# First key-weight tile loaded and rounded in two column halves, nine opening steps, and GpSimd adds ahead of LayerNorm's channel sums

### What does this kernel compute?

```python
def layernorm(x, g, b):
    mu = jnp.mean(xf, axis=-1, keepdims=True)
    var = jnp.mean(jnp.square(xf - mu), axis=-1, keepdims=True)
    y = (xf - mu) * lax.rsqrt(var + EPS)
    return (y * g + b)
...
def conformer_conv(a, gate, dw_w, dw_b, ln_g, ln_b, pw_w, pw_b):
    u = a * jax.nn.sigmoid(gate)
    u = causal_dwconv(u, dw_w, dw_b)                 # 31 taps, 256 channels
    u = jax.nn.silu(layernorm(u, ln_g, ln_b))
    return u @ pw_w + pw_b
...
h = rmsnorm(x, norm1_g[l])
proj = h @ w_in[l]                                   # 1024 x 1024 by 1024 x 2304
c_a, c_g, p_in, q, k, v = jnp.split(proj, split_at, axis=-1)
```

### What was edited?

The first weight tile is loaded in two column halves, with token tile 0 between them; ScalarE and VectorE split each half by itself, so high and low parts of weights are counted one higher from then on. TensorE runs nine opening steps instead of fourteen, then the three products of the first two column slices from the first half, then those of the last two slices. GpSimd adds the two channel halves (and later the two halves of the squares) in SBUF, and TensorE multiplies the one result with the tile of ones.

```diff
--- before.py
+++ after.py
@@ -61,7 +61,8 @@
 
 OWN_GATE, OWN_A, OWN_POOL, OWN_Q, NOWN = 0, 2, 4, 6, 10
 OWN_SLOTS = 6
-WARM_STEPS = 14
+WARM_STEPS = 9
+HALF = D_ATTN // 2
 W_RING = 3
 W_SLOTS = W_RING + 2
 ROW_STEP = 3
@@ -221,7 +222,7 @@
         names = """x_high x_low w_high w_low k_step k_ready k_read k_high k_low q_high q_low
             squared var_ready root_ready rstd_ready ones_rounded diag_ready row_ready row_read ones_set own_scaled own_ready own_read sig_done u_done halo_set conv_ready
             pool_mean job_ready z_ready z_read stick_done tr_ready tr_read at_zero
-            ln_centred ln_squared ln_scaled ln_affine swish_done
+            ln_centred ln_folded ln_squared ln_scaled ln_affine swish_done
             rows_used x1_ready x1_added x1g_done x1_squared sum2_set x1_high x1_low sum2_ready var2_ready root2_ready rstd2_ready
             col_ready col_set gate_ready gate_read taps_done gelu_done val_high val_low val_ready val_scaled
             valT_ready inner_done inner_high inner_low down_high down_low down_done
@@ -233,7 +234,7 @@
         y_done = [sem(f"y_done{h}") for h in range(2)]
         dma = {}
         for name, slots in (("vecs", 1), ("consts", 1), ("gains", 1), ("small", 2), ("x", X_SLOTS),
-                            ("wk", KT), ("wv", W_SLOTS), ("xn", TT), ("own", OWN_SLOTS), ("wout", KT),
+                            ("wk", KT), ("wk_first", 1), ("wv", W_SLOTS), ("xn", TT), ("own", OWN_SLOTS), ("wout", KT),
                             ("gate", TT), ("val", 2), ("down", 4), ("xo", 1), ("fg", 1), ("y", 2)):
             dma[name] = [sem(f"{name}_loaded{n}") for n in range(slots)]
 
@@ -376,7 +377,7 @@
                     load("wk", k, weight_rows(k), io["wk"][k])
                     return
                 if k >= KT + W_SLOTS:
-                    sp.wait_ge(s["w_low"], k - W_SLOTS + 1)
+                    sp.wait_ge(s["w_low"], k - W_SLOTS + 2)
                 load("wv", (k - KT) % W_SLOTS, weight_rows(k), io["wv"][k - KT])
 
             def load_x(n):
@@ -398,11 +399,13 @@
                     sp.wait_ge(s["own_ready"], j - OWN_SLOTS + 1)
                 load("own", j % OWN_SLOTS, own_w[:, j % OWN_SLOTS], io["own_w"][j])
 
-            for k in range(KT):
+            load("wk_first", 0, wk_raw[:, 0, 0:HALF], io["wk"][0][:, 0:HALF])
+            load_x(0)
+            load("wk", 0, wk_raw[:, 0, HALF:], io["wk"][0][:, HALF:])
+            load_x(KT)
+            for k in range(1, KT):
                 load_weights(k)
                 load_x(k)
-                if k == 0:
-                    load_x(KT)
             load("consts", 0, consts[:], io["consts"])
             for n in range(KT + 1, 2 * KT):
                 if n >= 2 * KT - 2:
@@ -411,7 +414,7 @@
             for t in range(2, TT):
                 load_rows(t)
             load("vecs", 0, vecs[:], io["vecs"])
-            sp.wait_ge(s["w_low"], KT)
+            sp.wait_ge(s["w_low"], KT + 1)
             for j in range(W_SLOTS):
                 load_own(j)
                 load_weights(KT + j)
@@ -439,7 +442,7 @@
                 load("down", f % 4, down_rows(f), io["down_w"][f])
 
 
-            sp.wait_ge(s["w_low"], 2 * KT)
+            sp.wait_ge(s["w_low"], 2 * KT + 1)
             load("xo", 0, xo[:], io["xT"][:, :, S - EXT:].rearrange("k p t -> p k t"))
             for t in range(TT - 2):
                 sp.wait_ge(s["job_ready"], JOB[f"V{t}"] + 1)
@@ -547,8 +550,13 @@
             mean(upper, 1, win_b)
 
 
+            pool.wait_ge(s["conv_ready"], 2)
+            tt(sum2[:], acc[:, 0, 0, :], acc[:, 1, 0, :], ALU.add).then_inc(s["ln_folded"], 1)
             pool.wait_ge(s["z_ready"], HEADS)
             nc.gpsimd.memset(aT[:, :, TT - 1, 0:HALO], 0.0).then_inc(s["at_zero"], 1)
+
+            pool.wait_ge(s["ln_squared"], 2)
+            tt(var2[:], ln_sq[:, 0, :], ln_sq[:, 1, :], ALU.add).then_inc(s["ln_folded"], 1)
 
             for b in range(KT // 2):
                 pool.wait_ge(s["x1_added"], b + 1)
@@ -577,15 +585,21 @@
             pe.wait_ge(s["ones_set"], 2)
             for _ in range(WARM_STEPS):
                 mm(bank[7][:, 0:P], ones[:], ones[:], start=True, stop=True)
+            pe.wait_ge(s["w_high"], 1)
             pe.wait_ge(s["x_high"], 1)
-            for c in range(PAIRS):
+            for c in range(PAIRS // 2):
                 key_product(0, 0, c, 0, 0)
+            pe.wait_ge(s["w_low"], 1)
+            for c in range(PAIRS // 2):
+                key_product(0, 0, c, 1, 0)
+            pe.wait_ge(s["x_low"], 1)
+            for c in range(PAIRS // 2):
+                key_product(0, 0, c, 0, 1)
             for k in range(KT):
-                pe.wait_ge(s["w_low"], k + 1)
+                pe.wait_ge(s["w_low"], k + 2)
                 pe.wait_ge(s["x_low"], X_POS[k] + 1)
-                for c in range(PAIRS):
-                    if k > 0:
-                        key_product(0, k, c, 0, 0)
+                for c in range(PAIRS // 2 if k == 0 else 0, PAIRS):
+                    key_product(0, k, c, 0, 0)
                     key_product(0, k, c, 0, 1)
                     ins = key_product(0, k, c, 1, 0)
                     if k == KT - 1:
@@ -641,7 +655,7 @@
 
                 name = f"V{t}"
                 if t == 0:
-                    pe.wait_ge(s["w_low"], 2 * KT)
+                    pe.wait_ge(s["w_low"], 2 * KT + 1)
                     pe.wait_ge(s["own_read"], 6)
                 wait_job_read(pe, name)
                 for k in range(KT):
@@ -698,9 +712,7 @@
             def channel_sums(name, src):
 
                 wait_side_bank(pe, name)
-                for i in range(2):
-                    ins = mm(side_bank(name), ones[:], src(i), start=(i == 0), stop=(i == 1))
-                ins.then_inc(side_ready[name], 1)
+                mm(side_bank(name), ones[:], src, start=True, stop=True).then_inc(side_ready[name], 1)
 
             def pool_maps(i):
                 wait_side_bank(pe, f"POOL{i}")
@@ -752,12 +764,12 @@
             pool_maps(0)
             halo_scores()
             transposes(6)
-            pe.wait_ge(s["conv_ready"], 2)
-            channel_sums("LN_SUM", lambda i: acc[:, i, 0, :])
+            pe.wait_ge(s["ln_folded"], 1)
+            channel_sums("LN_SUM", sum2[:])
             values(6, lambda: transposes(7))
             pool_maps(1)
-            pe.wait_ge(s["ln_squared"], 2)
-            channel_sums("LN_VAR", lambda i: ln_sq[:, i, :])
+            pe.wait_ge(s["ln_folded"], 2)
+            channel_sums("LN_VAR", var2[:])
             values(7, lambda: transposes(HEADS))
 
             def mix_rows(n):
@@ -922,8 +934,13 @@
             act.dma_start(gains[:], io["gains"]).then_inc(dma["gains"][0], 16)
             act.wait_ge(s["ones_set"], 1)
             warm_up(ACT.Sqrt)
+            act.wait_ge(dma["wk_first"][0], 16)
+            A(w_hi[:, 0, 0:HALF], wk_raw[:, 0, 0:HALF], ACT.Copy).then_inc(s["w_high"], 1)
             act.wait_ge(dma["gains"][0], 16)
-            for n in X_ORDER:
+            x_high(0)
+            act.wait_ge(dma["wk"][0], 16)
+            A(w_hi[:, 0, HALF:], wk_raw[:, 0, HALF:], ACT.Copy).then_inc(s["w_high"], 1)
+            for n in X_ORDER[1:]:
                 if n < KT:
                     w_high(n)
                 x_high(n)
@@ -1149,7 +1166,7 @@
             tsc, stt, tt = nc.vector.tensor_scalar, nc.vector.scalar_tensor_tensor, nc.vector.tensor_tensor
 
             def w_low(k):
-                dve.wait_ge(s["w_high"], k + 1)
+                dve.wait_ge(s["w_high"], k + 2)
                 tt(w_lo[:, k % KT, :], weight_rows(k), w_hi[:, k % KT, :].bitcast(F32),
                    ALU.subtract).then_inc(s["w_low"], 1)
 
@@ -1169,8 +1186,15 @@
                 own.done(tt(t, t, v, ALU.mult))
                 return stt(dst, t, 1.5, r, ALU.add, ALU.mult)
 
+            dve.wait_ge(s["w_high"], 1)
+            tt(w_lo[:, 0, 0:HALF], wk_raw[:, 0, 0:HALF], w_hi[:, 0, 0:HALF].bitcast(F32),
+               ALU.subtract).then_inc(s["w_low"], 1)
             dve.wait_ge(dma["gains"][0], 16)
-            for n in X_ORDER:
+            x_low(0)
+            dve.wait_ge(s["w_high"], 2)
+            tt(w_lo[:, 0, HALF:], wk_raw[:, 0, HALF:], w_hi[:, 0, HALF:].bitcast(F32),
+               ALU.subtract).then_inc(s["w_low"], 1)
+            for n in X_ORDER[1:]:
                 if n < KT:
                     w_low(n)
                 x_low(n)
```

### Where does the old version spend its time?

The page is one execution under the profiler, slowest core; times in us unless marked ns, Lnnn a source line. Parts: engine busy times, 40 slices in busy tenths (PEclk is TensorE's granted clock), DMA queues, the critical chain, the costliest instruction groups (busy, mean ns, idle before and its releaser), DMA issues.

```text
span 270.1 us, 4207 instructions; the slowest of 8 cores (266.6 to 270.1 us)
## 1 busy us (share of the span) xinstructions
PE 261.5 (97%) x1658; PEld 228.0 (84%) x1658; DVE 184.3 (68%) x318; ACT 141.4 (52%) x224; POOL 28.2 (10%) x44
## 2 busy tenths in 40 slices
PE   8799999999999999999999999999999999999991
PEld 7688888899977787878889999889889988999980
DVE  1676333696889999995200358598786986878863
ACT  3766284626016566748530554391764367446733
POOL 1104210358071000000000030000000000000000
PEclk9799999999999999999999999999999999999998
DMA  5999999959402524118999589918999999993002
GB/s 122 312 247 283 308 319 311 336 128 334 150 5 75 155 78 143 47 46 274 305 338 330 151 214 338 319 73 234 302 355 299 329 315 358 313 305 149 2 0 78
DMA packets 19043, 59.29 MB, mean 220 GB/s; under 512 B 2000, under 2 KB 4432, under 8 KB 18384
## 3 DMA queue, kind: packets, MB, share of 16 engines
q1 hardware_dynamic: 18736, 58.75, 69.2%
q10 hardware_dynamic: 288, 0.27, 0.3%
HBM read 58.49 MB, written 0.52 MB: 219 GB/s over the span
## 4 chain that ended last, share of the span: by engine, by line
PE 95%; DMA 2%; ACT 1%; issue 0%; DVE 0%; SPq 0%; DVEq 0%; ACTq 0%
PE psum L566 39%; PE psum L572 17%; PE psum L806 15%; PE psum L636 7%; PE psum L775 6%; PE psum L694 3%; PE psum L735 3%; PE psum L668 2%; DMA x_raw<-in_xT 2%; PE psum L835 1%; PE psum L680 1%; PE psum L717 0%; PE psum L604 0%; PE psum L702 0%; PE psum L871 0%; PE psum L671 0%
## 5 line engine op out<-in xcount | busy, mean ns | idle before, releaser
L1294 DVE TENSOR_TENSOR val_lo<-val_raw,val_hi 128x1024 fp32r<-128x1024 f32 (+1 forms) x24 | 26.0, 1131 | 25.7 <-ACT val_hi L1059 25.7
L806 PE MATMUL psum<-x1g,gate_w 128*128 128x130 f32 x352 | 41.3, 275 | 0.0
L806 PEld LDWEIGHTS psum<-x1g,gate_w 128*128 128x128 f32 x352 | 40.6, 191 | 0.4
L572 PE MATMUL psum<-x_hi,w_hi 128*128 128x512 f32 x64 | 25.1, 401 | 1.8 <-ACT x_hi L910 1.8
L566 PE MATMUL psum<-w_hi,x_hi 128*128 128x512 f32 x64 | 26.1, 408 | 0.0
L572 PE MATMUL psum<-x_lo,w_hi 128*128 128x512 f32 x64 | 25.6, 401 | 0.0
L572 PE MATMUL psum<-x_hi,w_lo 128*128 128x512 f32 x64 | 25.5, 398 | 0.0
L566 PE MATMUL psum<-w_hi,x_lo 128*128 128x512 f32 x64 | 25.1, 392 | 0.0
L566 PE MATMUL psum<-w_lo,x_hi 128*128 128x512 f32 x64 | 25.0, 390 | 0.0
L1059 ACT ACTIVATE val_hi<-val_raw 128x1024 fp32r<-128x1024 f32 (+1 forms) x24 | 21.6, 978 | 0.0
L1160 DVE SCALAR_TENSOR_TENSOR x_lo<-x_raw,gains,x_hi 128x512 fp32r<-128x512 f32 x16 | 12.5, 795 | 11.6 <-ACT x_hi L910 11.6
(11 more groups left out here) (174 smaller groups left out, 511.0 us busy)
## 6 DMA issues: line engine op xcount, KB each, us to landing
gate_w<-in_gate_w SPq DMA_DIRECT2D x22, 512.0 KB, 9.6
val_raw<-in_val_w SPq DMA_DIRECT2D x5, 2048.0 KB, 14.0
own_w<-in_own_w SPq DMA_DIRECT2D x10, 512.0 KB, 14.8
down_raw_a<-in_down_w SPq DMA_DIRECT2D x10, 512.0 KB, 6.5
down_raw_b<-in_down_w SPq DMA_DIRECT2D x10, 512.0 KB, 7.5
x_raw<-in_xT SPq DMA_DIRECT2D x16, 256.0 KB, 8.0
wk_raw<-in_wk SPq DMA_DIRECT2D x8, 256.0 KB, 8.0
xn_a<-in_xn SPq DMA_DIRECT2D x4, 512.0 KB, 8.9
```

The source lines that it names most:

```text
L572: return mm(bank[PAIRS * h + c].rearrange("p (t n) -> p t n", n=P), (w_hi, w_lo)[a][:, k, c * P:(c + 1) * P], (x_hi, x_lo)[b][:, HT * h:HT ...
L806: ins = mm(bank[4 + m % 2][:, i * 256:i * 256 + EXT], gate_w[:, (f + i) % TT, k, :], x1g[:, k, :], start=(k == 0 and i == 0), stop=(k == K ...
L1294: tt(val_lo[:, k, 0:n], val_raw[:, g % 2, k, 0:n], val_hi[:, k, 0:n].bitcast(F32), ALU.subtract).then_inc(s["val_low"], 1)
```

### How long did it take before?

| | |
|---|---|
| Time, median of 3 (lowest to highest) | 270.17 us (269.81 to 272.15) |
| The profiled execution's own time | 271.92 us |
| Span of the slowest core (core 7); of cores 0 to 6 | 270.1 us; 266.6, 267.7, 267.0, 268.4, 268.2, 268.3, 267.1 us |
| Mean granted TensorE clock, core 7; cores 0 to 6 | 0.990; 0.993 to 0.999 |
| Busy on core 7: TensorE, VectorE, ScalarE, GpSimd | 97%, 68%, 52%, 10% |
| TensorE idle between 6.45 and 8.30 us | cores 0, 2, 5, 6: none; 1: 0.98; 3: 1.23; 4: 1.24; 7: 1.84 us |
| Chain that ended last, core 7 | TensorE 95%, DMA 2%, ScalarE 1% |

### What was expected?

TensorE was taken to set the end from its first key product on. From 270.17 us, 0.8 us of earlier start and 0.3 us in LayerNorm gave 269.1; allowing for a clock penalty, 269.2 us was predicted, range 267.9 to 271.3.

### Faster or slower?

Slower: a run takes 0.51% more time than it did.

The changed kernel takes 272.39 us (271.57 to 273.8, 15 runs) beside 270.61 us (269.81 to 272.35, 15 runs) of the kernel before, measured together. The ratio of the two is 1.0051 with a 95% interval of 1.0029 to 1.0072: slower by about half a per cent, where 269.2 us in a range of 267.9 to 271.3 was forecast. Slow executions, in which the clock of a die or a core was lower, are left out of every ratio here.

A forecast was written before the change was run, and what follows sets the result against it.

The forecast's parts named there:

- the clock loss: First key products on late cores: after pauses over 2 us the clock falls, 1.8 us lost, 270.9 us; two chances in five.
- 0.8 us of earlier start: Opening: fewer steps and a smaller load ahead of the token tile start the slowest core's key products 0.8 us earlier.
- early cores gain from fewer steps: Opening on TensorE: nine steps remove ten of 28 passes, about 1.9 us, which frees the early cores.
- 128 KB less ahead of the token tile: Opening loads on late cores: 128 KB instead of 256 KB ahead of the token tile, 0.5 us at about 250 GB/s.
- TensorE bounds the opening stretch: From the first key product TensorE works almost without a break, so a gain there reaches the end unless data run short.
- LayerNorm's term: LayerNorm's two sums: half of each 0.37 us sum of four passes goes, 0.4 us at most, 0.3 taken.
- GpSimd's adds hidden: Ahead of LayerNorm's sums: GpSimd's add has from 117.65 to 122.86 us and hides; the squares end some 3 us early.

### Why was the prediction wrong?

**The main cause.** The change is slower because nine opening steps end at 4.90 to 5.24 us, 1.55 to 3.52 us before the first token tile lets the key products begin, and TensorE then runs those products at its lower clock level (0.35 to 0.44 us for each of the first twelve on the eight cores, where 0.24 is the full pace). On four cores the clock had not risen before the products (first rise at 9.84 to 13.30 us), on the other four it rose about when the steps ended (4.40 to 5.37 us) and fell again at 7.82 to 8.78 us, within 0.5 us of the first product's start. The kernel before with nine steps in place of fourteen, and nothing else, took 271.84 us (four runs) beside 269.96, ratio 1.0068 (1.0046 to 1.009); the changed kernel with fourteen steps again took 269.77 us beside the same 269.96. The whole change made 272.39 us of 270.61. One constant accounts for the loss.

**The loss by the trace.** In the mean of the eight cores the span rose from 267.9 to 269.4 us. The first product started 0.48 us later (7.31 to 7.79 us), and the stretch from it to the end grew by 1.0 us (260.6 to 261.6 us), although LayerNorm's part of that stretch shrank by 0.4. So the lower clock took about 1.4 us more; all eight cores had it, where in the kernel before one core had it (0.37 us a product) and seven ran at 0.24. With fourteen steps in the changed kernel the same stretch was 259.9 us, some 1.6 us shorter. The 0.48 us of later start is not shown to belong to the change: with the same loads and fourteen steps the first product started at 7.05 us.

**The step that failed: how likely the clock loss is.** The prediction left the clock loss out of its sum. It named one, a clock that falls after a longer pause, as its other outcome and gave it two chances in five, with a price of 1.8 us. The size was nearly right: 1.9 us with the nine steps alone. The chance was wrong, as the products ran slowly on all eight cores. It was read from one late core whose pause was 1.84 us, as a risk for late cores only. But the forecast itself had taken away 1.9 us of steps and moved the token tile by only 0.5 us, so by its own terms the pauses of the four late cores, 1.2 to 1.8 us, had to grow by 1.4 us to 2.6 us and more, past what had cost that core its clock; and one such core sets the time. The likeliest case should have held the penalty.

It also overlooked a second sign, which was in the profile of the kernel before: the opening steps' passes take 421 ns at first, and the first shorter one is the 18th to the 27th of 28. Eighteen passes end about where the clock rises, or before it. On five of the eight cores of the changed kernel no pass was shorter than 420 ns, so the clock had not risen when the pause began. On four of these it rose only after 2.8 to 5.7 us of products, and there no pause took a higher clock away: the forecast's mechanism, a clock that falls after a long pause, fits the other four cores. The Trainium skill, in TensorE: Matmul & The Clock Gate, Part 1, puts it this way: "the default state is throttled, and activity releases the throttle". The trace agrees: in the kernel before, with fourteen steps, every core's passes fell from 421 to 274 or 275 ns while the steps ran.

**Which matters more, the pause or too few steps.** With the nine steps held back so that the products followed them without a pause, the first twelve products took 0.261 us each in the mean, against 0.381. On the five cores whose steps had ended at the lower level it was 0.25 to 0.31 us, as the clock rose 0.4 to 1.9 us after the first product's start. So it is the pause behind short steps that made the loss long. Its length alone doesn't decide, though: in the kernel before with nine steps one core ran at 0.24 us a product after 1.89 us of pause, and another at 0.38 after 0.75 us. The clock changes on record show the difference: on the first the clock rose at 5.82 us, inside the pause, on the second only at 9.72 us, well after its first product at 5.99. In all seven profiled executions the clock fell near the first product on seven cores, each after a pause of 1.84 us or more, and on none after a pause of up to 1.66 us. What sets the moment of the rise was not settled.

**The second failure: 0.8 us of earlier start.** The prediction let early cores gain from fewer steps and late ones from 128 KB less ahead of the token tile. Early cores did start earlier where the tile was there (in the kernel before with nine steps four cores started at 5.6 to 6.0 us, where its earliest had been 6.11), but the time is the slowest core's. And the half tile brought nothing: the token tile reached ScalarE at 6.92, 6.16, 6.24 and 6.44 us in the mean of the four kernels with halves, and at 6.12, 5.68 and 6.04 us in the three without. One reading of the difference is visible in the changed kernel's core 0. DMA rates from 1 to 9 us in 40 slices:

```profile
DMA  0000137638990000000397499899999999979764
GB/s 0 0 0 0 41 124 230 171 77 73 31 51 0 0 0 0 0 0 0 143 225 113 164 364 272 307 333 399 415 400 410 399 410 410 358 195 215 123 143 72
```

Each slice is 0.2 us. About 0.16 MB arrives, then nothing for 1.4 us, and only then the token tile (ScalarE starts on it at 6.94 us). On the kernel before, the same core shows such a stop too, but after 0.8 MB, with the token tile already there. What stops the transfers was not tried and stays open, and so does whether it follows the halves; one execution of each kernel is too few for that. The kernel with the halved weight tile alone, and fourteen steps, took 269.88 us beside 269.96, ratio 0.9996 (0.9984 to 1.0007): the rearranged loads and products neither cost nor gained anything that the runs can show. A further 0.44 us of the 3.2 us by which the forecast missed lies in the base: the forecast started from 270.17 us, the median of three runs, and over fifteen the kernel before took 270.61.

**What held.** TensorE bounds the opening stretch, and a loss at its first products reached the end. LayerNorm's term had the right size: 0.15 and 0.14 us from each sum to the next product instead of 0.37, and 0.4 us less from the first product to the end on cores at full pace, with GpSimd's adds hidden. It is too small to show in the time: with GpSimd's adds alone, in the kernel before, 269.65 us beside 269.96, ratio 1.0009 (0.9984 to 1.0034).

### What carries over to other kernels?

Opening steps on TensorE had two ends to meet here: to last until the clock has risen, which the passes' own durations show, and until the first real operands are there; a step cut from them is a gain only on a core that has its operands by then. On several cores the slowest decides, so read first-product times and paces on every core and ask what the change does to the latest one. When a forecast holds a penalty as the other side, put its condition through the forecast's own numbers before giving it a chance.

### What was unexpected of the hardware?

- The same opening steps, begun at 1.03 us, raised the clock at 4.12 us on one core and at 7.05 us on another, over the 32 cores of the four kernels with fourteen steps.
- After steps that had ended at the lower level, one core ran its first four products in 1.87 us though the pause was only 0.75 us, and another, whose clock rose during its pause of 1.89 us, lost nothing.
- The granted clock can read 1.00 over a stretch at the lower level when the trace records no change up to then: six products in 2 us beside eleven at the upper level. Durations of like instructions (421 beside 275 ns for a pass of 128 columns) tell the level.
- GpSimd's add of two 128x130 tiles took 2.32 us while VectorE's scan of 2.28 us ran beside it, and a like add 0.41 us later on. The slack of 5 us ahead of the sum hid it.
